# A fifth recurrence level computed as four 16-row blocks instead of one masked 128x128 product

## The edit

`MASKED`, the number of levels with a full product and a mask of their own, goes from 6 to 5. Level 5 gets four products of 16 key rows by 16 query columns, written over level 0's product as levels 6 and 7 are. The full product of level 5 and its predicated copy go; the first mask, built from the same constant, now covers level 5 also. The constant array is 128 columns narrower. The exponents of level 5 are computed as before.

```diff
-MASKED = 6
+MASKED = 5
...
                         if lev == 0:
-                            for top_, s0, n in ((6, 0, 32), (6, 64, 32), (7, 0, 64)):
+                            for top_, s0, n in ((5, 0, 16), (5, 32, 16), (5, 64, 16), (5, 96, 16),
+                                                (6, 0, 32), (6, 64, 32), (7, 0, 64)):
                                 nc.tensor.matmul(level_bank(0)[s0:s0 + n, s0 + n:s0 + 2 * n],
                                                  level(top_)[:, s0:s0 + n], level(top_)[:, s0 + n:s0 + 2 * n],
                                                  start=True, stop=True)
...
                     for k in range(3):
-                        for g in range(2):
+                        for g in range(2 if 3 + k < MASKED else 1):
```

## The program it belongs to

```python
def hgrn2_chunkwise(q, k, log_f, v):
    ...
    def step(S, inp):
        qc, kc, lfc, vc = inp
        b = jnp.cumsum(lfc, axis=2)
        o_inter = jnp.einsum('bhtk,bhkv->bhtv', qc * jnp.exp(b), S)
        diff = b[:, :, :, None, :] - b[:, :, None, :, :]
        decay = jnp.exp(jnp.where(causal[:, :, None], diff, MASK_VALUE))
        A = jnp.einsum('bhtk,bhsk,bhtsk->bhts', qc, kc, decay)
        o_intra = jnp.einsum('bhts,bhsv->bhtv', A, vc)
        ...
        return S_new, o_inter + o_intra
```

## Baseline

| | |
|---|---|
| median of three runs | 3377.86 us (3376.49 to 3378.57) |
| profiled execution, its own time | 3379.62 us |
| its span in the trace | 3377.8 us |
| granted TensorE clock over the span | 0.987 |
| TensorE matmul busy | 3236.6 us (96%) |
| VectorE busy | 2538.5 us (75%) |
| ScalarE busy | 1386.4 us (41%) |
| GpSimd busy | 2055.1 us (61%) |

### One profiled run, no edit

How to read it: one execution, slowest core, us unless ns; L and a number is a source line. 1 busy time by engine, 2 the same in 40 slices (tenths; PEclk the granted TensorE clock), 3 DMA queues, 4 the chain that set the end, 5 groups by cost and what they waited for, 6 DMA issues and landing times. The chain is left out here.

```text
span 3377.8 us, 47082 instructions
## 1 busy us (share of the span) xinstructions
PE 3236.6 (96%) x17370; PEld 2888.0 (86%) x17370; DVE 2538.5 (75%) x4654; ACT 1386.4 (41%) x2726; POOL 2055.1 (61%) x1388
## 2 busy tenths in 40 slices
PE   5999899999999999999989998999999999999996
PEld 4787689999999988888777876899999999888885
DVE  5965359886876588888877734698769656888887
ACT  1235013466666533333212531135666664333331
POOL 5931677666677655555479046766666776555552
PEclk9999899999999999999999999999999999999998
DMA  3210224687899999999623012256888999999994
GB/s 122 89 68 26 88 75 159 230 294 298 298 334 355 354 387 370 360 361 363 245 75 99 32 51 88 76 200 239 302 301 300 348 352 357 384 364 361 359 362 154
DMA packets 312676, 817.12 MB, mean 242 GB/s; under 512 B 22272, under 2 KB 119552, under 8 KB 309120
## 3 DMA queue, kind: packets, MB, share of 16 engines
q1 hardware_dynamic: 112256, 349.02, 29.8%
q0 software_dynamic: 73728, 268.47, 20.6%
q10 hardware_dynamic: 126464, 196.63, 16.6%
HBM read 712.84 MB, written 101.19 MB: 241 GB/s over the span
## 5 line engine op out<-in xcount | busy, mean ns | idle before, releaser
L1247 POOL TENSOR_TENSOR u_lo<-panel,u_hi 128x1024 fp32r<-128x1024 f32 x256 | 619.4, 2420 | 318.0 <-ACT u_hi L1052 314.5
L594 PE MATMUL ps<-hT_hi,u_lo 128*128 128x384 f32 x2048 | 700.3, 342 | 0.0
L594 PE MATMUL ps<-hT_lo,u_hi 128*128 128x384 f32 x2048 | 684.6, 334 | 0.0
L594 PE MATMUL ps<-hT_hi,u_hi 128*128 128x384 f32 x2048 | 684.5, 334 | 0.0
L594 PE MATMUL ps<-v_hi,w_lo 128*128 128x512 f32 x1536 | 597.7, 389 | 0.1
L594 PE MATMUL ps<-v_hi,w_hi 128*128 128x512 f32 x1536 | 597.5, 389 | 0.0
L594 PE MATMUL ps<-v_lo,w_hi 128*128 128x512 f32 x1536 | 597.5, 389 | 0.0
L1264 POOL TENSOR_TENSOR v_lo<-panel,v_hi 128x1024 fp32r<-128x1024 f32 x128 | 311.6, 2434 | 381.7 <-ACT v_hi L1114 381.6
L1199 POOL TENSOR_TENSOR ring_hi<-panel,cst 128x512 fp32r<-128x512 f32 x244 | 275.4, 1129 | 432.1 <-PE ps L574 254.6
L1114 ACT CAST v_hi<-panel 128x1024 fp32r<-128x1024 f32 x256 | 269.1, 1052 | 641.8 <-PE ps L594 637.9
L1052 ACT CAST u_hi<-panel 128x1024 fp32r<-128x1024 f32 x256 | 268.1, 1048 | 445.4 <-PE ps L594 442.5
(11 more groups left out here) (264 smaller groups left out, 5670.1 us busy)
## 6 DMA issues: line engine op xcount, KB each, us to landing
panel<-in_u SPq DMA_DIRECT2D x256, 512.0 KB
panel<-in_v SPq DMA_DIRECT2D x256, 512.0 KB
gate_scratch<-arena ACTq DMA_DIRECT2D x24, 2048.0 KB
act_scratch<-arena ACTq DMA_DIRECT2D x124, 384.0 KB
arena<-act_scratch ACTq DMA_DIRECT2D x62, 768.0 KB
arena<-gate_scratch ACTq DMA_DIRECT2D x62, 768.0 KB
panel<-in_w_in SPq DMA_DIRECT2D x28, 1024.0 KB, 5.2
panel<-in_wq SPq DMA_DIRECT2D x16, 1024.0 KB, 5.1
```

The costliest lines, as they stand in the source:

```text
L594: mm = nc.tensor.matmul(o, lhs[a], rhs[b_], start=(start and n == 0), stop=(stop and n == 2))
L1247: pr.mark(nc.gpsimd.tensor_tensor(u_lo[:, j % URING].rearrange("p c n -> p (c n)"), u_tile(j), u_hi[:, j % URING].rearrange("p c n -> p (c ...
```

## On the chip

The kernel needs nearly the same time, 0.15% less.

The changed kernel took 3374.74 us, median of 20 runs (3369.82 to 3378.91), against 3379.23 us for the kernel before (20 runs, 3376.49 to 3381.04). The ratio is 0.9985, 95% interval 0.9979 to 0.9992: faster by about 5 us, with an interval of 2.7 to 7.1. The direction of the forecast was wrong.

The account below looks back on a forecast made before the run. TensorE was taken to bound the recurrence stage: 0.36 to 0.48 us added less 0.25 removed a tile gives 3.5 to 7.4 us more in 32; after waits, about 3 to 4 us more, 3381.3 us, between 3374 and 3387.

Parts of the forecast that it names:

- The direction of the forecast: Whole kernel: about 3 to 4 us slower, below 0.2%; chances 0.12 faster by over 0.2%, 0.71 within, 0.17 slower.
- the price of a narrow product: TensorE, each tile: eight added 16-wide records at 0.045 us, 0.36 us; at 0.06 each, 0.48 us.
- a fixed part: TensorE: a 32-wide record takes a third of a 128-wide one's time, so 16 columns will hardly be cheaper.
- TensorE sets the pace of the stage: Recurrence stage: TensorE bounds it, its matmuls busy 24.40 of 25.00 us, VectorE 21.57.
- the copies were slack: VectorE: dropping one predicated copy a tile frees some 7 to 9 us in 32 tiles, nearly all of it slack.
- about 1 us of waits: TensorE's waits for the predicated copies, about 1 us, set against its added work.
- some 0.2 us at each layer's end: Masks of each layer's last tile lie on the path and end 0.2 us sooner.
- The other side: VectorE sets the pace of most tiles, each shorter by 0.22 to 0.29 us; about 3370 us; no separate chance given.
- Level 5's product: TensorE, each tile: two 128x128 records go, 0.124 us each, 0.25 us for both.
- the two engines' work would hide some of each other's: VectorE's dropped copy was mostly slack; TensorE's short waits for ScalarE take up part of its new work, unsized.

## Afterwards

### Why the prediction was wrong

**The cause.** The change made the kernel faster by about 5 us (ratio 0.9985) mainly because it takes time from TensorE, which sets the pace of most of the stage: what it adds there is almost free. Dropping level 5's full product takes 0.223 us of TensorE time from a tile, and the four 16-wide products put back only 0.050. That is 0.173 us a tile. Dropping the predicated copy shortens by 0.2 us the few steps in which TensorE waits, directly or through ScalarE, for VectorE; a step is the time from the start of one tile's level products to the start of the next tile's. At the full clock a layer's stage became about 2.65 us shorter. With one copy a tile put back, three steps of the first layer at the full clock grew by 0.61 us together, so the copies are worth about 0.6 us a layer and TensorE's part is the other 2 us: about 1.2 and 4 us in two layers.

**The step that failed: the price of a narrow product.** The prediction read 0.18 us for four 32-wide records, divided, got 0.045 each with "a fixed part", and asked 0.36 to 0.48 us a tile for the eight 16-wide records. They cost 0.050 in all, about an eighth of it. The sum then came out as 0.11 to 0.23 us more of TensorE a tile instead of 0.173 less. When the same products were issued three times over, sixteen records more cost 0.100 us, 6.3 ns each, near the 6.7 ns of 16 columns at 2.4 GHz (the granted clock was 1.00). The 0.18 us had been measured from the first 32-wide record to the first 64-wide one, so it held the gap between two widths, 0.126 us by the single records; that gap stayed 0.126 with four, twelve or 28 records in front of it. With all narrow products out, the way from level 0 to level 1 fell from 0.810 to 0.223 us. The change puts its 16-wide products beside 32-wide ones, and so adds no such gap.

The gaps stand where the width goes from 128 to 32 or less (0.205 us between starts, against 0.112 between 128-wide records), to 64 (0.126) and back (0.152, then 0.213 to the second 128-wide record). The Trainium skill, page "TensorEngine Tiling (Array Packing)", section "Key Properties", says that changing the tiling mode drains TensorE. The trace agrees as to where the gaps stand; no run here separates the change of width from the rest that changes there, as the narrow products are also written over level 0's product.

The Trainium skill, page "TensorEngine Tiling (Array Packing)", section "Instruction Overhead", gives about 60 cycles for each matmul however short. An estimate from that page, at 2.4 GHz, is 0.2 us for eight records. The measured 0.050 decides against it here.

**TensorE sets the pace of the stage: right for most tiles, not all.** The prediction took the busy shares of a 25 us window (24.40 us against 21.57) and concluded that the copies were slack but for about 1 us of waits and some 0.2 us at each layer's end. With level 5's full product put back, unread, three of the four steps between tiles 4 and 8 grew by its 0.22 us, but the step from tile 6 to tile 7 did not move (6.59 us). With the copy put back it was the other way round: three steps did not move, and that one grew by 0.2 (6.58 to 6.79). Before tile 6's softmax maxima VectorE has six subtractions of the next head to make behind its copies, and ScalarE then has three exponentials; so a copy less in tile 5 brings ScalarE's copy in tile 6, and with it TensorE, 0.2 us forward. The prediction had looked for a direct wait of TensorE for the copies (0.4 us in the first layer), which is not where this delay shows.

Of the direct waits only half went, 0.19 us a layer (0.38 to 0.19 us), and not about 1 us in all. The 0.2 us at each layer's end came to nothing: from the last tile's start to the end of the stage it took 24.26 us both after the change and with the copy put back (24.44 before), so what was gained there is TensorE's.

**The other side.** The prediction named it as VectorE setting the pace of most tiles, each shorter by the copy's 0.22 to 0.29 us, time about 3370 us. It does so only in some steps, worth about 1.2 us, and the kernel became faster mainly in a way that the prediction hadn't named. The measured 3374.74 us still lies between the 3374 and 3387 us stated, near the lower end: the range was wide enough for that, with the forecast's direction wrong.

**The terms that held.** Level 5's product was put at 0.25 us and measured 0.22. That TensorE sets the pace of most tiles was right, and it is why its saving counted. That the two engines' work would hide some of each other's was right.

**What stays open.** The split of about 4 and 1.2 us comes from the traces. The timed runs show TensorE's part: with level 5's full product put back the ratio was 1.0004 (0.9995 to 1.0014), apart from the 0.9985 (0.9979 to 0.9992) of the change. They don't show the copies' part: with the copy put back it was 0.9996 (0.9986 to 1.0006), and the intervals overlap. What the copies are worth while the clock is at half, and how much of the measured 5 us comes from the stretches at half clock, which differ from run to run (the changed kernel's runs lie between 3369.82 us at a granted clock of 0.989 and 3378.91 at 0.986), isn't shown. The copies alone taken out of the kernel before weren't tried.

### What to carry to other kernels

Price an added small instruction by the distance between neighbours of its own kind, never by a distance that runs over into the next kind: a change of width or mode hides in it. Narrow products placed among others of their width may cost only their columns, while the first one of a group costs the change.

Busy shares of a long window hide which engine sets the pace of which tile. The distances between equal instructions in successive tiles show it; where the tiles differ, something off the average path limits some of them, and a copy that "nobody waits for" can be worth nearly its full length there through a third engine, and one tile later.

### What the runs showed of the hardware

- 16-wide fp32 products (128 rows by 16 columns, 16 moving columns, output at partitions 0, 32, 64 and 96) cost 6.3 ns a record when more of them were added, 0.100 us for sixteen, while 128-wide ones start 0.112 us apart.
- A passage into narrow widths and back was dear: 0.54 us for the six narrow records of a tile before the change, 0.587 for the fourteen after it, and in both 0.10 us more before the second 128-wide record behind them.
- 32- and 16-wide records started 5 to 46 ns apart, the two 64-wide ones 107 ns apart.
